# The last block's attention in 32 units of half a head, with quarters of projections between their steps

**Profile.** One profiled execution on the slowest core, in us unless ns is written; L12 is line 12 of the kernel. 1 busy time (PEld: TensorE's weight loads), 2 busy tenths in 40 slices (PEclk: granted clock), 3 DMA queues, 4 the chain that ended last, 5 costly groups with the idle time before them and its releaser, 6 DMA issues.

```text
span 2425.8 us, 31429 instructions
## 1 busy us (share of the span) xinstructions
PE 2178.9 (90%) x13686; PEld 1866.0 (77%) x13686; DVE 1030.8 (42%) x1745; ACT 711.2 (29%) x1166; POOL 0.2 (0%) x4
## 2 busy tenths in 40 slices
PE   6998888889989998889899988878888889788997
PEld 6998777889989996678789953634457567678997
DVE  5553242445546552323265526152222244326665
ACT  4332213333334332232343312011113112304442
POOL 0000000000000000000000000000000000000000
PEclk9999998999999999999999989998777899899999
DMA  7543231134535452221055558210011122134540
GB/s 273 191 174 122 87 104 35 36 144 178 189 139 192 174 191 70 87 87 36 19 208 181 184 185 337 87 51 19 18 35 35 35 69 93 46 156 144 189 178 29
DMA packets 41496, 291.59 MB, mean 120 GB/s; under 512 B 4752, under 2 KB 5904, under 8 KB 6416
## 3 DMA queue, kind: packets, MB, share of 16 engines
q1 hardware_dynamic: 38736, 282.08, 32.2%
q10 hardware_dynamic: 2624, 7.50, 0.8%
HBM read 288.52 MB, written 1.05 MB: 119 GB/s over the span
## 4 chain that ended last, share of the span: by engine, by line
PE 85%; DVE 7%; ACT 4%; issue 2%; DMA 1%; ACTq 0%; DVEq 0%; SPq 0%
PE ps L551 84%; DVE rstd L1640 1%; DMA ring<-in_w_last 1%; DMA pl<-in_p_layers 1%; DVE hT L1644 0%; DVE hT L1646 0%; PE ps L995 0%; DVE hl L1662 0%; DVE hT L1648 0%; ACT b_prob_t L1503 0%; ACT wh L1246 0%; DVE b_stat L2007 0%; DVE hT L1809 0%; DMA ctxT<-in_ctxT 0%; ACT b_prob L1494 0%
## 5 line engine op out<-in xcount | busy, mean ns | idle before, releaser
L551 PE MATMUL ps<-hh,wh 128*128 128x256 f32 x1760 | 506.3, 288 | 25.2 <-DVE hl L1662 24.3
L551 PE MATMUL ps<-hl,wh 128*128 128x256 f32 x1760 | 502.3, 285 | 0.0
L551 PE MATMUL ps<-hh,wl 128*128 128x256 f32 x1760 | 502.2, 285 | 0.0
L551 PE MATMUL ps<-hT,ring 128*128 128x256 f32 (+1 forms) x1376 | 394.7, 445 | 19.6 <-DVE hT L1648 12.7
L551 PEld LDWEIGHTS ps<-hT,ring 128*128 128x128 f32 x1376 | 275.7, 204 | 130.5 <-issue 83.2
L551 PEld LDWEIGHTS ps<-hh,wh 128*128 128x128 f32 x1760 | 341.3, 194 | 30.6 <-issue 26.2
L551 PEld LDWEIGHTS ps<-hl,wh 128*128 128x128 f32 x1760 | 342.4, 195 | 0.0
L551 PEld LDWEIGHTS ps<-hh,wl 128*128 128x128 f32 x1760 | 342.3, 194 | 0.0
L1658 DVE TENSOR_TENSOR wl<-ring,wh 128x1024 fp32r<-128x1024 f32 x220 | 258.9, 1219 | 28.1 <-ACT wh L1246 28.1
L551 PE MATMUL ps<-xh,dh 128*128 128x256 f32 x880 | 249.1, 283 | 0.9 <-DVE xl L1682 0.9
L551 PE MATMUL ps<-xl,dh 128*128 128x256 f32 x880 | 249.0, 283 | 0.0
(11 more groups left out here) (369 smaller groups left out, 2443.8 us busy)
## 6 DMA issues: line engine op xcount, KB each, us to landing
ring<-in_w_layers SPq DMA_DIRECT2D x172, 1024.0 KB, 4.8
ring<-in_w_last SPq DMA_DIRECT2D x97, 1024.0 KB, 4.9
bias<-in_cl ACTq DMA_DIRECT2D x1, 1152.0 KB, 20.9
cs<-in_cs ACTq DMA_DIRECT2D x1, 1088.0 KB, 5.0
xT<-in_xT ACTq DMA_DIRECT2D x1, 1024.0 KB, 10.4
ctxT<-in_ctxT ACTq DMA_DIRECT2D x1, 1024.0 KB, 7.2
out_x<-hT ACTq DMA_DIRECT2D x1, 1024.0 KB, 4.8
pw<-in_p_wide ACTq DMA_DIRECT2D x2, 384.0 KB, 13.0
```

The lines of the kernel that those rows point to most:

```text
L551: return te.matmul(out, lhsT, rhs, start=start, stop=stop, skip_group_check=group)
```

**Starting point.**

| what | before |
|---|---|
| median of 3 runs | 2431.61 us |
| the profiled execution's own time | 2427.57 us |
| its span in the trace | 2425.8 us |
| PE busy | 2178.9 us (90%) |
| DVE busy | 1030.8 us (42%) |
| ACT busy | 711.2 us (29%) |
| mean granted TensorE clock | 0.935 |

**Task.**

```python
qa = apply_rope(lat('a_q'), cos, sin);  ka = apply_rope(lat('a_k'), cos, sin)
ya = window_attention(qa, ka, va, kac, vac, a_sink)          # softmax over 256 + 256 keys and a sink
qg = apply_rope(rms_norm(lat('c_q'), c_q_norm), cos, sin);  kg = apply_rope(rms_norm(lat('c_k'), c_k_norm), cos, sin)
yg = grid_attention(qg, kg, vg, kgc, vgc)                    # softmax over 256 + 256 keys
xs_c, bm_c, cm_c, dt_c = ssm_inputs(ctxp('b_xbc'), ctxp('b_dt'), ...)   # conv of 3 taps, silu, softplus
yf_c, hf_c = ssd_scan(xs_c, dt_c[:, :, 0], a_coef[0], bm_c, cm_c, h0, need_ctx_out)
xs, bm, cm, dt = ssm_inputs(lat('b_xbc'), lat('b_dt'), ...)
```

**Patch.** The stage's list is built by hand. The unit is now half a head (one of two query tiles), 32 in all, each with semaphore counts of its own for score, exponential, flip, apply and scaling. A projection xbc is cut into quarters of two k tiles and z into halves of four; the banks stay the same. One such piece lies between a unit's score and the flip, another between the flip and the apply, and the apply is that of the unit before. ScalarE's copy and VectorE's taps have steps of their own ("pad", "taps3"), one and two slots behind the last quarter. Rope runs in the order of ROPES, and only what the first heads need comes ahead of the first score; the other ropes and the norms are dealt out over units 0 to 12 (EXTRA) and use the turn bank. dt, silu, the products for the context states (now with a buffer of two halves, xw) are cut into parts. The norm of q and k takes exp(-0.5 ln(x)) on ScalarE in place of a square root there and a reciprocal on VectorE.

```diff
-GRID = [("grid_norm", i) for i in range(5)] + [("rope", j) for j in range(10)] + [("b_score", 0)]
-for _h in range(16):
-    GRID += ([("b_score", _h + 1)] if _h < 15 else []) + [("b_flip", _h), ("b_apply", _h)] + ([("b_join", _h // 2)] if _h % 2 else [])
-SSM = []
+ROPES = [8, 0, 1, 2, 3, 9, 4, 5, 6, 7]
+EXTRA = {0: ("rope", 1), 1: ("grid_norm", 0), 2: ("rope", 2), 3: ("grid_norm", 1), 4: ("rope", 3), 5: ("grid_norm", 2), 6: ("rope", 9),
+         7: ("grid_norm", 3), 8: ("rope", 4), 9: ("grid_norm", 4), 10: ("rope", 5), 11: ("rope", 6), 12: ("rope", 7)}
+UNITS = 32
+FILL = [[("dt", 2)], [("dt", 3)]]
+FILL += [[("xbc", j, q)] for j in range(12) for q in range(4)] + [[("z", i, q)] for i in range(8) for q in range(2)]
 for _j in range(12):
-    SSM += [("xbc", _j), ("turn", _j)]
-SSM += [("z", 0), ("dt",), ("z", 1), ("softplus",), ("z", 2), ("cumsum",), ("z", 3), ("xbc_silu",), ("z", 4), ("ctx_state", 0),
-        ("z", 5), ("ctx_state", 1), ("z", 6), ("z", 7)]
-BOTH_ORDER = spread(GRID, SSM)
+    FILL[4 * _j + 6].append(("pad", _j))
+    FILL[4 * _j + 7].append(("taps3", _j))
+    FILL[4 * _j + 9].append(("turn", _j))
+FILL[2].append(("dt_end",))
+FILL[4].append(("softplus",))
+FILL[8].append(("cumsum",))
+FILL[9].append(("cum_end",))
+FILL[55].append(("silu", 0))
+FILL[56] += [("xw", 0), ("xw", 1)]
+FILL[57] += [("ctx", 0), ("ctx", 1), ("h0", 0), ("silu", 1)]
+FILL[60] += [("xw", 2), ("xw", 3)]
+FILL[61] += [("ctx", 2), ("ctx", 3), ("h0", 1)]
+BOTH_ORDER = [("rope", 8), ("dt", 0), ("rope", 0), ("dt", 1), ("b_score", 0)]
+_left = list(FILL)
+for _u in range(UNITS):
+    BOTH_ORDER += ([("b_score", _u + 1)] if _u + 1 < UNITS else []) + _left.pop(0) + [("b_flip", _u)] + _left.pop(0)
+    BOTH_ORDER += ([("b_apply", _u - 1)] if _u else []) + ([EXTRA[_u]] if _u in EXTRA else [])
+    BOTH_ORDER += [("b_join", _u // 4 - 1)] if _u and _u % 4 == 1 and _u > 4 else []
+BOTH_ORDER += [step for group in _left[:1] for step in group] + [("b_apply", UNITS - 1)] + [step for group in _left[1:] for step in group] + [("b_join", 7)]
...
+        def b_score(u):
+            h, ti = divmod(u, 2)
+            br, j, r = h // 8, h // 2, lanes(h)
+            te.wait_ge(s.rope, max(ROPES.index(j), ROPES.index(8 + br)) + 1)
+            if u >= 2:
+                te.wait_ge(s.b_exp, u - 1)
+            if br == 0:
+                mm(ps[ti][:, 0:T], ident, column(b.cs, CS, "window")[:, ti * T:(ti + 1) * T], start=True, stop=False, group=True)
+            mm(ps[ti][:, :], b.q8[r, j, ti * P:(ti + 1) * P], b.kr[r, br, :], start=br == 1, stop=True, group=True).then_inc(s.b_sm, 1)
+
+        def b_flip(u):
+            h, ti = divmod(u, 2)
+            te.wait_ge(s.b_exp, u + 1)
+            if h:
+                te.wait_ge(s.b_pt_v if ti else s.b_pt, h)
+            for kt in range(4):
+                m = te.transpose(ps[2 + ti][:, kt * P:(kt + 1) * P], b.b_prob[:, h % 2, ti, kt * P:(kt + 1) * P], ident)
+            m.then_inc(s.b_flip, 1)
+
+        def b_apply(u):
+            h, ti = divmod(u, 2)
+            te.wait_ge(s.b_pt_v if ti else s.b_pt, h + 1)
+            if u:
+                te.wait_ge(s.b_oc, u)
+            o = h // 8 * P + h % 2 * HD
+            for kt in range(4):
+                m = mm(ps[4][:, ti * HD:(ti + 1) * HD], b.b_prob_t[:, ti, kt * P:(kt + 1) * P], b.vt2[:, kt, o:o + HD], start=kt == 0, stop=kt == 3)
+            m.then_inc(s.b_om, 1)
...
+        def xbc(j, q):
             u = unit_of("xbc", DEPTH, j // 2)
+            if q == 0:
+                banks["xbc"] = proj("xbc", j, 0)
+                if j % 2 == 0:
+                    landed(te, s, u)
+            w = half(u, j % 2)
+            for k in (2 * q, 2 * q + 1):
+                m = mm(banks["xbc"][:, :], w[:, k, :], b.hT[:, k, :], start=k == 0, stop=k == KT - 1)
+            if q == 3:
+                m.then_inc(s.xp, 1)
...
             sc.wait_ge(s.gnm, i + 1)
-            act(buf, ps[i % 2][:, 0:width], ACT.Sqrt, bias=EPS6, scale=1.0 / HD).then_inc(s.grt, 1)
+            act(buf, ps[7][:, 0:width], ACT.Ln, bias=EPS6, scale=1.0 / HD).then_inc(s.grt, 1)
+            sc.wait_ge(s.grt, 2 * i + 1)
+            act(buf, buf, ACT.Exp, scale=-0.5).then_inc(s.grt, 1)
...
+        def b_score(u):
+            h, ti = divmod(u, 2)
+            mx, neg = (b.b_stat[:, h % 2, k + ti:k + ti + 1] for k in (0, 2))
+            ve.wait_ge(s.b_sm, u + 1)
+            reduce(mx, ps[ti][:, :], AX.X, ALU.max).then_inc(s.own_v, own.one())
+            settle()
+            if u >= 4:
+                ve.wait_ge(s.b_exp, u - 3)
```

More of the change, by code:

```diff
@@ L216 @@
-BOTH_ORDER = spread(GRID, SSM)
-PROJ_USES = {"xbc": 1, "z": 1, "dt": 1, "cumsum": 1, "ctx_state": 2}
-PROJ_LIST = [(step, k) for step in BOTH_ORDER for k in range(PROJ_USES.get(step[0], 0))]
+ROPES = [8, 0, 1, 2, 3, 9, 4, 5, 6, 7]
+EXTRA = {0: ("rope", 1), 1: ("grid_norm", 0), 2: ("rope", 2), 3: ("grid_norm", 1), 4: ("rope", 3), 5: ("grid_norm", 2), 6: ("rope", 9),
+         7: ("grid_norm", 3), 8: ("rope", 4), 9: ("grid_norm", 4), 10: ("rope", 5), 11: ("rope", 6), 12: ("rope", 7)}
+UNITS = 32
@@ L219 @@
+BOTH_ORDER += [step for group in _left[:1] for step in group] + [("b_apply", UNITS - 1)] + [step for group in _left[1:] for step in group] + [("b_join", 7)]
+PROJ_LIST = []
+for _step in BOTH_ORDER:
+    if (_step[0] in ("xbc", "z") and _step[2] == 0) or _step in (("dt", 0), ("cumsum",)):
+        PROJ_LIST.append((_step, 0))
+    elif _step in (("ctx", 0), ("ctx", 2)):
+        PROJ_LIST += [(_step, 0), (_step, 1)]
 PROJ_AT = {use: g for g, use in enumerate(PROJ_LIST)}
@@ L225, in proj_taken @@
     i = args[0] if args else 0
-    return {"xbc": (s.xpad, i + 1), "z": (s.gpe, i + 1), "dt": (s.ssm_v, 1), "cumsum": (s.ssm_v, 4), "ctx_state": (s.h0, 2 * i + k + 1)}[name]
-TURN_LIST = [step for step in BOTH_ORDER if (step[0] == "turn" and step[1] < 10) or step[0] == "b_join"]
+    return {"xbc": (s.xpad, i + 1), "z": (s.gpe, i + 1), "dt": (s.ssm_v, 1), "cumsum": (s.ssm_v, 4), "ctx": (s.h0, i + k + 1)}[name]
+TURN_LIST = [step for step in BOTH_ORDER if (step[0] == "turn" and step[1] < 10) or step[0] in ("b_join", "rope", "grid_norm")]
 TURN_AT = {step: g for g, step in enumerate(TURN_LIST)}
@@ L235, in turn_taken @@
     name, i = TURN_LIST[g]
-    return (s.xev, i + 1) if name == "turn" else (s.b_join, i + 1)
+    return {"turn": (s.xev, i + 1), "b_join": (s.b_join, i + 1), "rope": (s.rope, ROPES.index(i) + 1 if name == "rope" else 0),
+            "grid_norm": (s.grt, 2 * i + 2)}[name]
 DIAG = [("diag", 0)]
@@ L251 @@
     sc_silu mod mod_row mod_flip mod_sum mods
-    lp lpe gsq gnm grt gn rot rope b_sm b_neg b_exp b_flip b_pt b_pt_v b_om b_oc b_turn b_join
+    lp lpe gsq gnm grt gn rot rope b_sm b_neg b_exp b_flip b_pt b_pt_v b_om b_oc b_turn b_join recip
     xp xpad xc xfl xev dt_mm ssm_v ssm_a acs_mm silu xw h0_mm h0
@@ L420, in place @@
     r.put("dtmp", [P, 3, 128])
-    r.put("xw", [P, DM])
+    r.put("xw", [P, 2, DM])
     r.put("acoef", [P, 32])
@@ L954, in last @@
             project(ps[j % 6][:, 0:T], half(u, j % 2), T).then_inc(s.lp, 1)
[L957 to L1007, removed]
+        te.wait_ge(s.lpe, 14)
         def turn_bank(step):
@@ L1013, in turn_bank, with grid_norm, rope @@
             return ps[7]
+        def grid_norm(i):
+            bank = turn_bank(("grid_norm", i))
+            te.wait_ge(s.gsq, i + 1)
+            width = T if i else 2 * T
+            mm(bank[:, 0:width], heads, b.nrm[:, i % 2, 0:width]).then_inc(s.gnm, 1)
+        def rope(j):
+            src = b.q8[:, j, :] if j < 8 else b.kr[:, j - 8, 0:T]
+            bank = turn_bank(("rope", j))
+            if j == 9:
+                te.wait_ge(s.gn, 1)
+            elif 4 <= j < 8:
+                te.wait_ge(s.gn, j - 2)
+            mm(bank[:, 0:T], column(b.cs, CS, "rot"), src).then_inc(s.rot, 1)
+        def b_score(u):
[24 more added lines that the diff above has]
+            m.then_inc(s.b_om, 1)
         def b_join(j):
             bank = turn_bank(("b_join", j))
-            te.wait_ge(s.b_oc, 2 * j + 2)
+            te.wait_ge(s.b_oc, 4 * j + 4)
             for ti in range(2):
@@ L1026, in proj, with z_proj @@
             return ps[5 + g % 2]
-        def xbc(j):
+        banks = {}
+        def xbc(j, q):
             u = unit_of("xbc", DEPTH, j // 2)
[L1030 to L1036, removed]
+            if q == 0:
[7 more added lines that the diff above has]
+                m.then_inc(s.xp, 1)
+        def z_proj(i, q):
             u, ti = unit_of("z", DEPTH, i // 2), i % 2
-            bank = proj("z", i)
-            if ti == 0:
-                landed(te, s, u)
+            if q == 0:
+                banks["z"] = proj("z", i, 0)
+                if ti == 0:
+                    landed(te, s, u)
             w = three(b.ring[u % SLOTS][:, :], KT)
-            for k in range(KT):
-                m = mm(bank[:, 0:T], b.hT[:, k, ti * P:(ti + 1) * P], w[:, k, :], start=k == 0, stop=k == KT - 1)
-            m.then_inc(s.gp, 1)
```

(166 more changed lines are left out.)

**Estimate beforehand.** The prediction took TensorE to set the pace in the last block's attention stage, paying in idle time and lowered clock. Gain 36 us idle + 44 us clock = 80 us, giving 2352 us; range 2325 to 2392 us.

**After the run.** Run time went down by 3.8%.

The changed kernel takes 2340.49 us, the median of 4 runs (2334.21 to 2345.30), against 2431.53 us before: a ratio of 0.9622, 95% interval 0.9598 to 0.9646, or 91 us less. The profiled execution is the slowest of the four, 2345.30 us with a span of 2343.5 us; the one of before (2427.57 us) was faster than all its timed ones, so that between the two traces the span is only 82.3 us shorter. The mean granted clock rose from 0.935 to 0.947 in it, and was 0.951 to 0.954 in the other three.

What follows compares the result with a forecast made beforehand.

Steps and rivals of the forecast that it cites:

- one pattern per head: Last block's attention stage: flips followed at once by the apply, which waits for copies, 2.33 us in the head shown.
- both gaps of a unit: Score to flip and flip to apply of a half head: two quarters and other work, some 7 us each.
- The idle time that would stay: TensorE in the attention stage: 20 of 56 us left for silu and its table loads, state products and softplus.
- The clock: TensorE in the attention stage: 44 of 59 us clock loss come back, since the drops stand beside the waits.
- The other side: Attention stage: doubled handovers couple engines, a half-head round exceeds 11.0 us; at 11.6 us about 2450 us; slower 0.04.

**Why the prediction was right, and which of its parts were not.**

The prediction forecast 2352 us, in a range from 2325 to 2392 us; the kernel takes 2340.49 us, 91 us less than before where 80 us were forecast. The direction and the mechanism held; that the sum came so near is in part luck, as its terms erred in both directions.

**The main cause: TensorE no longer waits for the copies of the transposed probabilities, because the product with v now comes after other work.** In the old kernel with nothing changed but that the product of a head comes after the next head's scores (with four slots in place of two for the small statistics), the kernel took 2380.1 us, 53 us less than before. In the changed kernel with the product put straight behind its own transposes it took 2395.3 us, 55 us more. Both ways that one step of the order is worth 53 to 55 of the 91 us. TensorE's waits for these copies add up to 34.9 us in the second of these kernels and are gone from the changed one.

The prediction called the idle time one pattern per head, this wait. That was too much: in the old kernel these waits are 18.7 us, and 7.9 us more that the profile books to issue, together 26.6 of the 56.9 us of idle time. The rest stood at the weighting of x for the context states (8.3 us), the taps, the norms and the ropes. The change removed most of that too, and so the idle time fell by 46 us.

**The pieces of projection.** The prediction filled both gaps of a unit and counted two quarters and about 7 us in each, against a chain of 2 to 2.5 us. By the list three quarters lie in each, and the trace has 8.6 us from the end of a score to the transposes of the same unit, against 1.7 us from there to the end of the exponential. So the margin was wider than counted, and wider than needed. With every projection whole in one slot the kernel took 2356.9 us, only 16 us more, and no wait for an exponential or for a copy came back. That the quarters matter was right; that they are what covers the waits was too much.

**Norms and ropes.** The prediction did not price the dealing out of the norms and ropes over the first 13 units. With all of them ahead of the first score again the kernel took 2334.8 us, no measurable difference. Some 23 us of the gain, those between the old kernel with the later product (2380.1 us) and the changed one with whole projections (2356.9 us), belong to the half-head units and the rest of the rewritten list; no run took them apart.

**The idle time that would stay.** The prediction left 20 of 56 us, for the silu and its table loads, the state products and softplus, without a row for the figure. The stage has 10.5 us left. None of TensorE's waits names a step of softplus or silu; those ahead of the state products, for a copy that ScalarE makes behind silu, are 1.7 us in all. So this term of the sum was mis-sized by 10 us. What waits are left were not on its list: 4.6 us behind the norm of q. Its logarithm and exponential reload ScalarE's tables at every turn, ten loads of 1.28 us where the old stage had none at the norm, and the transposes behind it need the same PSUM bank. With those loads away (and with them the norm's root, which that kernel leaves out) it took 2329.0 us, 11.5 us less than the changed one. The Trainium skill, "ScalarE: Activation LUTs", section "Table sets: the hidden batching unit", says that ln(x) and then exp(x) cost one table load, since one set has both; here the trace shows a load ahead of each of the two, five and five, and the measurement decides.

**The clock.** The prediction said that 44 of the 59 us lost to the clock come back, since the falls stand beside the waits; 39 us came back. The size was nearly right and the reason half of it. The waits do carry a part: with the later product alone the old kernel's loss fell from 59 to 35 us, and with the product straight behind its transposes the changed kernel's rose from 20 to 36 us. Falls stood beside waits of 2.3 us and went when those waits shrank to 1.0 us (the kernel without the table loads had full clock from 1650 us to the end of the stage). But waits of 0.8 and 1.2 us, one per unit, left the clock at 1.00 for 50 us on end and stood beside short falls later. And the longest fall of the changed kernel, 1590 to 1610 us at 1.2 GHz, has no long wait at all: TensorE is busy 10.0 of 10 us in matmuls of 32 columns, scores and transposes; from 1590 to 1620 us lie 12 of the 20 us still lost. With the 32-column projection and one of 512 columns in each other's places, the clock stayed at 1.00 up to 1600 us and fell to 0.83 and 0.64 in the next two stretches, where the thin matmuls then stood. The prediction had kept 15 us for that case, from one stretch of the old trace at 0.50 with TensorE busy throughout, and 20 us were lost in all. The Trainium skill, "TensorE: Matmul & The Clock Gate", section "What's actually happening", says that the default state is throttled and activity releases the throttle, by how busy the engine has been recently. The trace agrees as far as the two levels go; but here the clock was at the lower one in stretches that the profile counts as fully busy.

**The sum.** Idle time gave 46 us where 36 were forecast, the clock 39 where 44 were; 5 us of busy time gained and 8 us lost outside the stage were in no term. Together that is the 82 us between the two profiled executions. The medians are 91 us apart; the other three executions of the changed kernel ran at a higher mean clock (0.951 to 0.954 against 0.947), so the clock's share in the median may be larger, but no trace of them shows where.

**The other side.** The prediction's way to a slower kernel, that twice as many handovers couple the engines until a round takes over 11.0 us, did not come: the stage took 263.1 / 32 = 8.2 us a unit and 6.9 us in a round at full clock, with VectorE busy 101 us of the stage's 263 and ScalarE 90 us.

**What to carry to other kernels.**

Where an engine hands data away and needs it back at once, put the consumer of the previous unit there instead: one step of the order gave 53 us, finer pieces of filler only 16 us more. Look for a bank or buffer that an added step shares with the main chain, and for the table loads that it brings; here ten loads still cost 11.5 us. Before calling a stage's idle time one pattern, add up that pattern's waits: here they were 26.6 of 56.9 us. Count TensorE's low clock as a cost of its own, and look at what kind of matmul stands where it falls before blaming a wait.

**What the runs showed of the hardware.**

- The granted clock was 1.2 GHz with TensorE busy 10.0 of 10 us by the profile, in a stretch with matmuls of 32 columns; 16 such instructions took 1.9 us at full clock and 3.5 us at half.
- Waits of 0.8 to 1.2 us once per 8.4 us, between pieces of 512 columns, left the granted clock at 1.00 from 1720 to 1770 us; from 1770 to 1860 us of the same execution it fell three times for a few us (two of them 0.83 over 10 us) with no wait longer than 0.96 us. Waits of 2.3 us stood beside falls to 0.66 and 0.83 over 10 us.
- A logarithm followed by an exponential loaded ScalarE's tables twice each time, five times of five, 1.28 us a load.
